# A hybrid encoder layer on four cores: one opening tensor for x and the first weights, own-token units ahead of the values, and other lending times for borrowed buffers

**Trace summary.** How to read it: one execution, slowest core, us unless ns; L and a number is a source line. 1 busy time by engine, 2 the same in 40 slices (tenths; PEclk the granted TensorE clock), 3 DMA queues, 4 the chain that set the end, 5 groups by cost and what they waited for, 6 DMA issues and landing times.

```text
span 672.4 us, 6485 instructions; the slowest of 8 cores (605.7 to 672.4 us)
## 1 busy us (share of the span) xinstructions
PE 606.1 (90%) x2818; PEld 269.0 (40%) x2818; DVE 109.7 (16%) x194; ACT 90.4 (13%) x152; POOL 6.0 (1%) x16
## 2 busy tenths in 40 slices
PE   6999999999998999999998999997788787787885
PEld 5868454458543334575532333322122122221221
DVE  4463735301202001121100100000000000000001
ACT  2023626012205112100001000000000000000000
POOL 0000000000000000000000000000000000000000
PEclk9999999989999999999999799999999999999999
DMA  7999535999899999999999999999999999999994
GB/s 283 420 420 367 217 125 224 423 417 420 337 411 421 421 423 420 421 420 420 421 421 420 422 421 423 419 421 422 421 421 422 420 422 422 420 421 422 422 421 177
DMA packets 37515, 262.36 MB, mean 390 GB/s; under 512 B 4200, under 2 KB 4208, under 8 KB 6384
## 3 DMA queue, kind: packets, MB, share of 16 engines
q1 hardware_dynamic: 36144, 256.71, 92.7%
q0 software_dynamic: 1056, 4.73, 1.8%
q10 hardware_dynamic: 288, 0.52, 0.2%
HBM read 261.41 MB, written 0.53 MB: 390 GB/s over the span
## 4 chain that ended last, share of the span: by engine, by line
PE 63%; DMA 33%; ACT 2%; DVE 0%; SPq 0%; issue 0%; DVEq 0%
PE ps L495 25%; DMA ring<-in_w_down 12%; DMA ring<-in_w_up 12%; PE ps L504 11%; PE ps L539 5%; DMA gla_area<-in_w_up 4%; DMA gla_area<-in_w_down 4%; PE ps L605 4%; PE ps L805 2%; PE ps L788 2%; PE ps L685 2%; PE ps L591 2%; PE ps L687 2%; PE ps L517 1%; PE ps L598 1%; DMA ring<-in_w_in 1%
## 5 line engine op out<-in xcount | busy, mean ns | idle before, releaser
L495 PE MATMUL ps<-ring,h 128*64 128x512 f32 x408 | 96.7, 609 | 13.5 <-DMA ring<-in_w_up 13.5
L504 PE MATMUL ps<-ring,gla_area 128*64 128x512 f32 x352 | 81.1, 598 | 8.7 <-DMA ring<-in_w_down 6.6
L495 PE MATMUL ps<-ring,gla_area 128*64 128x512 f32 x256 | 58.8, 598 | 3.3 <-DMA ring<-in_w_down 2.7
L495 PEld LDWEIGHTS ps<-ring,h 128*64 128x64 f32 x408 | 27.4, 138 | 78.4 <-issue 50.0
L504 PEld LDWEIGHTS ps<-ring,gla_area 128*64 128x64 f32 x352 | 23.5, 136 | 60.8 <-issue 39.3
L1379 DVE TENSOR_SCALAR stage<-ps,stat 128x512 f32<-128x512 f32 x8 | 6.0, 750 | 247.6 <-PE ps L495 247.6
L1093 ACT ACTIVATE gla_area<-ps 128x512 f32<-128x512 f32 x8 | 4.8, 597 | 259.4 <-PE ps L517 259.4
L539 PE MATMUL ps<-h_all,ring 128*128 128x256 f32 x128 | 31.6, 409 | 3.5 <-DMA ring<-in_w_in 3.5
L495 PEld LDWEIGHTS ps<-ring,gla_area 128*64 128x64 f32 x256 | 17.0, 136 | 37.7 <-issue 28.7
L504 PE MATMUL ps<-gla_area 128*64 128x512 f32 x120 | 27.4, 597 | 2.9 <-DMA gla_area<-in_w_down 2.2
L539 PEld LDWEIGHTS ps<-h_all,ring 128*128 128x128 f32 x128 | 26.1, 206 | 9.0 <-issue 5.1
(11 more groups left out here) (252 smaller groups left out, 534.2 us busy)
## 6 DMA issues: line engine op xcount, KB each, us to landing
ring<-in_w_up SPq DMA_DIRECT2D x39, 1024.0 KB, 27.1
ring<-in_w_down SPq DMA_DIRECT2D x32, 1024.0 KB, 27.3
ring<-in_w_in SPq DMA_DIRECT2D x28, 1024.0 KB, 14.0
ring<-in_xk SPq DMA_DIRECT2D x13, 1024.0 KB, 21.4
gla_area<-in_w_down SPq DMA_DIRECT2D x13, 1024.0 KB, 27.2
ring<-in_xq SPq DMA_DIRECT2D x12, 1024.0 KB, 14.5
ring<-in_xv SPq DMA_DIRECT2D x12, 1024.0 KB, 23.3
ring<-in_w_out SPq DMA_DIRECT2D x11, 1024.0 KB, 20.7
```

Of the source, the lines that this page charges most:

```text
L495: mm = pe.matmul(ps[c * TOK:(c + 1) * TOK, bank, :], rows(kk), slot(s)[:, HALF * kk + c, :], start=start and kk == 0, stop=stop and kk == ...
L504: mm = pe.matmul(ps[c * TOK:(c + 1) * TOK, Y_BANK[k] + b, :], rows, slot(s)[:, HALF * b + c, :], start=start, stop=stop, tile_position=(0, ...
```

**Starting point.**

| | us |
|---|---|
| median of 3 runs | 674.21 (673.86 to 674.57) |
| the profiled execution | 674.37, span of its slowest core 672.4 |
| TensorE matmul busy | 606.1 (90%) |
| VectorE busy / ScalarE busy | 109.7 / 90.4 |
| bytes moved | 262.36 MB, mean 390 GB/s |
| chain that ended last | TensorE 63%, DMA 33%, ScalarE 2% |

**Computes.**

```python
h = rmsnorm(x, norm_mix_pre)                    # x: 256 tokens x 2048
aq, ak, av, bq, bk, bv, bg, zf, zb, cx, cy = split(h @ w_in)
oa = windowed_gqa(aq, ak, av, rel_bias, attn_sink)
ob = gla_mixer(bq, bk, bv, bg, zf, zb, ...)     # gated linear attention, both directions
oc = rglru_mixer(cx, cy, ...)                   # convolution, gates, linear recurrence
x = x + rmsnorm(concat(oa, ob, oc) @ w_out, norm_mix_post)
h = rmsnorm(x, norm_x_pre)
memn = rmsnorm(mem, norm_mem)
x = x + rmsnorm(cross_attention(h, memn, xq, xk, xv, xo), norm_x_post)
h = rmsnorm(x, norm_ff_pre)
x = x + rmsnorm(square(relu(h @ w_up)) @ w_down, norm_ff_post)
```

**Change tried.** x's first part (512 of its 2048 features, for all tokens) and the first `w_in` slot, which came as two and three transfers on two queues behind `early`, come as two transfers of one new tensor `opening`: the gain `norm_mix_pre`, then half of x's part and half of the slot, then the other halves. They are issued first, ahead of `early`, and SyncE issues both. The first slot is read from there, in `lru_area`, and so takes no ring buffer. On TensorE the units aq and cy/bg come ahead of bv (the slot order goes cx, bq, aq, cy/bg, bv, ak), and the state, pair and output products of the linear attention move in among bv's and ak's slots. The lending times change with it: one half of `h_all` is no longer lent before `xv`, the other half from the last ak slot until ten slots into `xq`; the buffers in `gla_area` now wait for the mixer's output product. ScalarE and VectorE have the same operations in another order.

```diff
-N_EARLY = _columns(EARLY, (("norm_mix_pre", KC), ("wz", KC * 2 * RANK), ("lru_lambda", 8), ("conv_w", 16),
+N_EARLY = _columns(EARLY, (("wz", KC * 2 * RANK), ("lru_lambda", 8), ("conv_w", 16),
...
-S_CX, S_BQ, S_BV, S_AQ, S_CB, S_AK = 0, 4, 8, 12, 20, 28
+S_CX, S_BQ, S_AQ, S_CB, S_BV, S_AK = 0, 4, 8, 16, 24, 28
...
-BUFFERS = RING + 10
-SPANS = [(b, 0, len(SLOTS)) for b in range(RING)] + [(GATES_BUFFER, S_BV + 4, len(SLOTS)), (LRU_KEPT, S_AQ + 4, len(SLOTS))]
-SPANS += [(b, S_AQ + 4, FIRST["w_out"] + 4) for b in LRU_LENT] + [(b, S_AK + 2 * (half + 1), FIRST["xq"]) for half, b in enumerate(H_LENT)]
-
-SPANS += [(CTX_LENT, S_CB + 7, FIRST["xv"])] + [(b, S_CB + 7, len(SLOTS)) for b in GLA_FREED]
+
+FIRST_BUFFER = RING + 10
+BUFFERS = RING + 11
+SPANS = [(FIRST_BUFFER, 0, 1)] + [(b, 0, len(SLOTS)) for b in range(RING)] + [(GATES_BUFFER, S_CB + 5, len(SLOTS)), (LRU_KEPT, S_CB + 6, len(SLOTS))]
+SPANS += [(b, S_CB + 4, FIRST["w_out"] + 4) for b in LRU_LENT] + [(H_LENT[1], S_AK + 4, FIRST["xq"] + 10)]
+SPANS += [(CTX_LENT, S_AK + 2, FIRST["xv"])] + [(b, S_AK + 2, len(SLOTS)) for b in GLA_FREED]
...
 def place_slots():
-    free = [(after, b, end) for b, after, end in SPANS]
+    free = [(after, b if b < FIRST_BUFFER else -1, end) for b, after, end in SPANS]
     fills, places = [0] * BUFFERS, []
     for s in range(len(SLOTS)):
         free = [f for f in free if s < f[2]]
         after, b, end = min(free)
         free.remove((after, b, end))
+        b %= BUFFERS
         fills[b] += 1
         places.append((b, fills[b], after))
         free.append((s + 1, b, end))
...
-        x_raw, x_sq = (v[:, 0:KC * SEQ].rearrange("p (k n) -> p k n", k=KC) for v in (lru_area, gla_area))
+        x_sq = gla_area[:, 0:KC * SEQ].rearrange("p (k n) -> p k n", k=KC)
+
+        area = Area(lru_area)
+        mix_gain = area.take(KC)
+        opening = lru_area[:, 0:KC + HALF * (SEQ + NB)], lru_area[:, KC + HALF * (SEQ + NB):KC + 2 * HALF * (SEQ + NB)]
+        (x_a, w_a), (x_b, w_b) = ((area.take(HALF, SEQ), area.take(HALF, NB)) for _ in range(2))
+        x_rest = area.take(KC - KPS, SEQ)
...
+        def x_chunk(kc):
+            return x_rest[:, kc - KPS, :] if kc >= KPS else (x_a, x_b)[kc // HALF][:, kc % HALF, :]
...
-                return (0, 3)[u]
+                return (1, 0)[u]
...
-        S_ps, o_ps, o_ssq_ps = banks(2, B_HEADS, B_VAL), banks(1, B_HEADS, TOK), ps[:, 2, 0:B_HEADS * TOK]
+        S_ps, o_ps, o_ssq_ps = banks(1, B_HEADS, B_VAL), banks(0, B_HEADS, TOK), ps[:, 1, 0:B_HEADS * TOK]
...
+                if b in (CTX_LENT, *GLA_FREED) and s < FIRST["xq"]:
+
+                    sp.wait_ge(o_mm, 1)
...
-            def load_x(i):
-                sp.dma_start(x_raw[:, 4 * i:4 * i + 4, :].rearrange("p k n -> p (k n)"), t["x"][i]).then_inc(x_landed[i], 16)
-
-
+
+            for half in range(2):
+                sp.dma_start(opening[half], t["opening"][:, half * opening[0].shape[1]:][:, 0:opening[half].shape[1]]).then_inc(opened[half], 16)
             sp.dma_start(early[:, :], t["early"]).then_inc(early_landed, 16)
-            whole = slot(0).rearrange("p c n -> p (c n)")
-            for c in range(2):
-                sp.dma_start(slot(0)[:, c, :], t["w_in"][0][:, c * NB:(c + 1) * NB]).then_inc(first_chunks[c], 16)
-            sp.dma_start(whole[:, 2 * NB:], t["w_in"][0][:, 2 * NB:]).then_inc(landed[PLACES[0][0]], 16)
             for i in range(1, 4):
-                load_x(i)
+                sp.dma_start(x_rest[:, KPS * (i - 1):KPS * i, :].rearrange("p k n -> p (k n)"), t["x"][i - 1]).then_inc(x_landed[i], 16)
                 load_slot(i)
...
+                if s0 == 0 and kc < KPS:
+                    return (w_a, w_b)[kc // HALF][:, kc % HALF, :]
...
-                    if kc < 2:
-                        pe.wait_ge(first_chunks[kc], 16)
                     if kc == 2:
                         pe.wait_ge(xg_ready, 2)
-                    if kc == 2 or kc % 4 == 0 and i > 0:
+                    if kc % 4 == 0 and i > 0:
...
+            unit(U_AQ, own_h)
             pe.wait_ge(la_ready, 1)
-            values(0)
-            values(1)
-
             pe.wait_ge(gate_sig, 2)
             end_decays((0, 1))
             pe.matmul(side_ps[:, 0, 0, :], after_m, la[:, 0, 0, :], start=True, stop=False)
@@ -637,45 +646,29 @@
             pe.matmul(side_ps[:, 1, 0, :], before_m, la[:, 0, 1, :], start=True, stop=True)
             pe.matmul(side_ps[:, 1, 1, :], ones[:, :], la[:, 0, 1, :], start=True, stop=False)
             pe.matmul(side_ps[:, 1, 1, :], before_m, la[:, 1, 1, :], start=False, stop=True).then_inc(side_mm, 1)
-            values(2)
+            pe.wait_ge(bqk_ready, 1)
+            unit(U_CB, own_h, range(0, 4))
             pe.wait_ge(ed_ready, 1)
             end_decays((2, 3))
             pe.wait_ge(side_ready, 1)
             gates(1, 0)
             pe.wait_ge(ed_ready, 2)
             gates(1, 1)
-            values(3)
-
-
-            pe.wait_ge(bqk_ready, 1)
-            unit(U_AQ, own_h, range(0, 4))
-            pe.wait_ge(ktilde_ready, 1)
-            pe.wait_ge(bv_ready, 1)
-            for hd in range(B_HEADS):
-                for tok in range(TT):
-                    mm = pe.matmul(S_ps[:, hd, :], k_tilde[:, tok, hd, :], v_tok[:, tok, hd * B_VAL:(hd + 1) * B_VAL], start=(tok == 0), stop=(tok == TT - 1))
-            mm.then_inc(S_mm, 1)
-            unit(U_AQ, own_h, range(4, 8))
-
+            unit(U_CB, own_h, range(4, 8))
+            turn(U_AQ)
+
+
+            values(0)
+            values(1)
             pe.wait_ge(gate_sig, 4)
             pe.wait_ge(qp_ready, 1)
             for hd in range(B_HEADS):
                 for lv in range(ENTRIES):
                     mm = pe.matmul(pair_ps[:, hd, lv * TOK:(lv + 1) * TOK], kp[:, hd, lv, :], qp[:, hd, lv, :], start=True, stop=True, tile_position=(0, OWN1))
             mm.then_inc(pair_mm, 1)
-            turn(U_AQ)
-
-
-            unit(U_CB, own_h, range(0, 6))
-            pe.wait_ge(qa_ready, 1)
-            pe.wait_ge(S_ready, 1)
-            pe.wait_ge(pair_ready, 1)
-            for hd in range(B_HEADS):
-                pe.matmul(o_ps[:, hd, :], S[:, hd, :], q_end[:, hd, :], start=True, stop=False)
-                mm = pe.matmul(o_ps[:, hd, :], v_tok[OWN1:P, 1, hd * B_VAL:(hd + 1) * B_VAL], at_own[OWN1:P, hd, :], start=False, stop=True,
-                               tile_position=(OWN1, 0))
-            mm.then_inc(o_mm, 1)
-            unit(U_CB, own_h, range(6, 8))
+            turn(U_CB)
+            values(2)
+            values(3)
 
             def keys_and_values(i):
                 arrive(S_AK + i)
@@ -687,12 +680,28 @@
                         mm = pe.matmul(v_ps[tok], h_all[:, kc, tok * P:(tok + 1) * P], w[:, A_KV * A_DIM:], start=start, stop=stop)
                 mm.then_inc(slots_used, 1)
 
+            pe.wait_ge(pair_ready, 1)
             keys_and_values(0)
-            turn(U_CB)
+            pe.wait_ge(qa_ready, 1)
+            pe.wait_ge(ktilde_ready, 1)
+            pe.wait_ge(bv_ready, 1)
+            for hd in range(B_HEADS):
+                for tok in range(TT):
+                    mm = pe.matmul(S_ps[:, hd, :], k_tilde[:, tok, hd, :], v_tok[:, tok, hd * B_VAL:(hd + 1) * B_VAL], start=(tok == 0), stop=(tok == TT - 1))
+            mm.then_inc(S_mm, 1)
+            keys_and_values(1)
+
+            pe.wait_ge(cy_ready, 1)
+            pe.wait_ge(S_ready, 1)
+            for hd in range(B_HEADS):
+                pe.matmul(o_ps[:, hd, :], S[:, hd, :], q_end[:, hd, :], start=True, stop=False)
+                mm = pe.matmul(o_ps[:, hd, :], v_tok[OWN1:P, 1, hd * B_VAL:(hd + 1) * B_VAL], at_own[OWN1:P, hd, :], start=False, stop=True,
+                               tile_position=(OWN1, 0))
+            mm.then_inc(o_mm, 1)
+            keys_and_values(2)
             pe.wait_ge(o_squared, 1)
             pe.matmul(o_ssq_ps, ones[:, :], o_sq.rearrange("p a n -> p (a n)"), start=True, stop=True).then_inc(o_ssq, 1)
-            for i in range(1, 4):
-                keys_and_values(i)
+            keys_and_values(3)
...
-                act.dma_start(x_raw[:, 2 * c:2 * c + 2, :].rearrange("p k n -> p (k n)"), t["x"][0][:, 2 * c * SEQ:2 * (c + 1) * SEQ]) \
-                    .then_inc((x_first, x_landed[0])[c], 16)
-            act.wait_ge(x_first, 16)
             for i in range(4):
-                act.wait_ge(x_landed[i], 16)
-                nc.scalar.activation(x_sq[:, 4 * i:4 * i + 4, :], x_raw[:, 4 * i:4 * i + 4, :], ACT.Square).then_inc(x_squared, 1)
+                if i == 0:
+                    for half, v in enumerate((x_a, x_b)):
+                        act.wait_ge(opened[half], 16)
+                        ins = nc.scalar.activation(x_sq[:, HALF * half:HALF * (half + 1), :], v, ACT.Square)
+                else:
+                    act.wait_ge(x_landed[i], 16)
+                    ins = nc.scalar.activation(x_sq[:, KPS * i:KPS * (i + 1), :], x_rest[:, KPS * (i - 1):KPS * i, :], ACT.Square)
```

(72 more changed lines are left out.)

**Effect.** Change in run time: -0.95%.

| | us |
|---|---|
| before, median of 4 runs | 674.05 (673.86 to 674.57) |
| changed, median of 4 runs | 667.22 (667.21 to 669.35) |
| ratio of the runs | 0.9905, 95% interval 0.9885 to 0.9926 |

The change takes 6.8 us, 0.95%. The profiled execution of the changed kernel was the slowest of its four, 669.35 us, with a span of 667.2 us; it shows less of the gain than the median does.

A forecast was written before the change was run, and what follows sets the result against it. The prediction took TensorE as the limit until the buffers are last full at 177 to 186 us, then transfers at 421 GB/s. 4 + 3.5 = 7.5 us less gave 666.7; 0.7 given back made 667.4 us, range 664.0 to 672.0.

The forecast's parts named there:

- the start: Layer's opening: an earlier first matmul and no wait inside the first slot, together about 4 us less, passed on whole.
- TensorE is the limit until the last full time and the DMA engines after it: Whole kernel: TensorE limits until the buffers are last full at 177 to 186 us, then transfers at 2.5 us a slot.
- the first matmul comes 1.2 us sooner: Layer's opening: TensorE's first matmul, which waits 5.99 us for weights, was to come 1.2 us sooner.
- the 2.95 us inside the first slot: First slot, 10.05 us against 7.10 for a later one: the extra 2.95 us were taken as waits that go.
- the new order only moves the stall: Mixer: landed slots at the last full time depend on TensorE's progress and buffer count; the order itself gains nothing.
- one more buffer is worth a slot, 2.5 us: Last full time, 177 to 186 us: one more buffer returns one slot's transfer, 2.5 us.
- The sum for lending and order together: 177 to 186 us: 2.5 us for one more buffer and up to 1 us more, 3.5 us in all.
- The 0.7 us given back for new waits of TensorE: Mixer: 0.7 us added back to the forecast for waits that the new order may bring.
- The feared loss behind the moved state and output products: Among ak slots: buffers behind the output product come free late, 8 us lost, about 676 us; slower had chance 0.07.

**Why the time came out as predicted, and which steps did not hold.**

The measured time, 667.22 us, is all but the predicted 667.4 us. That is in part luck: the start was put 3 us too high, the new order at nothing, and a fall of TensorE's clock, which the prediction did not reckon with, came at a better time than before.

**The main cause.** From about 188 us on, when the buffers have been full for the last time, the transfers run without a break at 421 GB/s, and from about 336 us on TensorE waits for them. So the kernel ends earlier by as much transfer time as it is ahead at that point. By 202 us the changed kernel has moved 71.41 MB on the mean core against 69.00: a lead of 5.7 us, in an execution that was the slowest of its four. By the medians it ends 6.8 us earlier. Two things besides the start make the lead, and each stops short without the other: the new order gives the transfers time to fill the buffers, and the later lending gives room for more slots at the last full time. Alone, the opening took 1.1 us off; opening and new order, without the lent half of `h_all`, 4.3 us; all three 6.8 us. Opening and later lending in the old order took 3.8 us.

**What the clock adds.** Besides a fall at about 370 us that every core has in every kernel, TensorE's granted clock falls to 0.50 for about 3.5 us between 139 and 211 us, on some cores and not on others. Where it falls before the last full time, TensorE uses the slots later and the core moves less. MB moved by 202 us, mean of the cores of each kind (their number in brackets):

| kernel | cores without the fall | cores with it |
|---|---|---|
| before | 69.67 (1) | 68.77 (3) |
| with the opening alone | 70.24 (2) | 69.27 (2) |
| with the later lending of `h_all` alone | 70.70 (1) | 69.79 (3) |
| with opening and later lending in the old order | 70.84 (1) | 70.58 (3) |
| changed, half of `h_all` not lent | 71.00 (4) | none |
| changed | 71.91 (2) | 70.91 (2) |

The cores with the fall have moved 0.9 to 1.0 MB less, 2.1 to 2.4 us, and only 0.6 us less where the transfers never pause. Not all of that is the fall, which costs TensorE 1.7 us (the same twelve products take 4.38 us instead of 2.70): these cores also leave the first slot 0.5 to 0.9 us later, by its slow pace. The kernel's time is that of its slowest core, and in each of 25 further executions of the kernel before this was a core with a mean clock of 0.992 or less; its cores at 0.991 and less spanned 671.3 us in the mean, those at 0.993 and more 669.1. In the changed kernel's three executions at 667.2 us all cores spanned 663.5 to 665.2 us, near the 664.3 of the profiled core without the fall; the profiled cores with it took 666.3 and 667.2. From 669.1 to 664.3 are 4.8 us, so I estimate that some 2 of the 6.8 us come from the clock, mostly from the fall no longer standing ahead of the last full time. When it fell in executions without a profile is not known. In the profiles of the four kernels in the old order it came before 202 us on 11 of 16 cores; in those of the four in the new order (the changed one, without the lent half, with an early stall put back, with a longer warm-up) on 3 of 16. Why is not shown.

**That TensorE is the limit until the last full time and the DMA engines after it: right.** TensorE has no idle time between 8.9 and 207 us in the kernel before. From 118 to 151 us the lead does not change, between 151 and 188 us, where the buffers are full, it falls from 14.1 to 5.7 us, and after that it stays within 0.6 us.

**That the first matmul comes 1.2 us sooner: right, 1.45 us on the slowest cores and 1.1 us in the mean of the four.** That this shift is passed on whole fits: the kernel with the opening alone was 1.1 us faster, interval 0.4 to 1.7 us. (The 5.99 us of the old chain's first row are the transfer; TensorE, at its warm-up until 5.42 us, was idle for 3.46 us.)

**That the 2.95 us inside the first slot are waits and go: wrong.** The start was put at 4 us and gave 1.1. The first slot, 10.05 us against 7.10 for a later one, still took 10.22 us in the changed kernel, although its weights and x were in place. In both kernels the slot's first instructions are slower than later ones. By operation and shape, changed kernel, in 12 to 13 us and then 15 to 16 us (the numbers behind the bar are busy us and mean ns of one, then idle us before it):

```profile
L548 PE MATMUL ps<-h_all,lru_area 128*128 128x256 f32 x4 | 1.9, 634 | 0.0
```

```profile
L548 PE MATMUL ps<-h_all,lru_area 128*128 128x256 f32 x7 | 1.7, 379 | 0.0
```

There is no idle time before them, so there was nothing to wait for. With four more warm-up products ahead of it, and no data sooner, the first slot took 7.17, 7.34, 7.65 and 9.14 us on the four cores, against 8.76 to 10.22: the extra time is the slow pace. The row that would have told this apart was in the old trace as well: it has 634 ns in 12 to 13 us and 394 ns in 15 to 16 us. A piece of the chain that is longer than its equals is a wait only if the engine is idle in it.

**That the new order only moves the stall: half right, and mis-sized.** Right was that an early full queue is not a gain in itself. Of 16.6 us of lead at 94 us, 5.7 are left at 202 us, and a stall put back at 85 to 94 us cost nothing: that kernel took 666.69 us against 673.49 of before. Wrong was that the landed slots at the last full time depend on TensorE's progress and the buffers alone. That holds only if the transfers reach the limit that the buffers set. In the kernel before they reached it just barely: from 118 to 202 us it moved 34.06 MB where 84 us at 0.421 allow 35.4, so only 3.1 us of pauses were left to win there. With the old order and the later lending the transfers ran through this stretch without a pause, at 420 GB/s, and the kernel took 669.95 us against 673.78, 3.8 us less; the new order with them gives 6.8. So the order is worth 3.0 us there by the medians (the intervals of the two ratios leave 1 to 4 us), and 2.5 us between cores whose clock did not fall, where the prediction had nothing for it. The buffers allow both kernels the same at the last full time, so this is the time to fill them: the lead at 118 us is 14.0 against 1.0 us. That the lead at 118 us is what counts, and not the one at 94, is read from these two traces; no run took it away alone.

**That one more buffer is worth a slot, 2.5 us: right.** The lending alone, in the kernel before, took 2.1 us off (interval 1.2 to 2.8). On top of opening and new order it is worth the difference of 6.8 and 4.3 us, 2.5 us. The sum for lending and order together was put at 3.5 us and is 5.7 by the medians. Between cores without the fall of the clock it is 1.67 MB, 4.0 us, so by this count most of what was missing in this term came with the clock.

**The 0.7 us given back for new waits of TensorE were not needed.** Its chain from 7.4 to 205.9 us has no gap, and the memory had landed when it was wanted: the first wait after w_out is for ScalarE in both kernels. The feared loss behind the moved state and output products did not come.

So the sum was 4 + 3.5 - 0.7 and should have been 1.1 + 5.7. Not tried was the new order with the old lending of the two `lru_area` buffers; how much of what the order gives without the lent half of `h_all` (3.2 us by the medians, 1.8 between cores without the fall) belongs to the two other slots that these buffers then hold stays open.

**What to carry to other kernels.**

In a streaming kernel count the bytes moved up to the end of the last stretch in which the buffers are full: that lead, over the rate, is what the end moves by, and it is the smaller of two limits, what the buffers can hold then and what the transfers had time to bring. Ask of each change which of the two binds, and what the other one allows; here the opening with either gave 3.8 to 4.3 us, with both 6.8. Compare cores that are alike in granted clock before the last such stretch, or a fall of the clock is booked as transfers. And before a long first piece is booked as a wait, look at its mean time per instruction and the idle time before it, on every core.

**What the runs showed of the hardware.**

TensorE's first layer matmuls run at a slower pace, 634 ns against 379 ns for the same shape. TensorE had worked on the warm-up for 2.5 us, from about 3 us on, and then been idle for 2.0 to 2.3 us in the changed kernel and 3.2 to 3.5 us in the kernel before. When the pace changes differs between the cores of one execution: at 12 to 15 us in the kernel before, at 11 to 14 us in the changed one. With nine warm-up products the idle time was 0.1 to 0.5 us; three cores had the fast pace by 9 us, the fourth at about 11.6 us. The rows of that fourth core in 12 to 13 us:

```profile
L548 PE MATMUL ps<-h_all,lru_area 128*128 128x256 f32 x7 | 1.7, 381 | 0.0
```

The granted clock in the windows of 0 to 17 us is 1.00 in both kernels, the 2.4 GHz level, so that column does not show the slow pace; only the time per instruction does. But 634 ns is what the same shape takes where the column does show the lower level. On the changed kernel's slowest core, window 158 to 160 us, granted clock 0.50 (1.2 GHz):

```profile
158.00:160.00 2.00, 2.00 (x6) 1.55 (x6) 0.00 (x0) 0.42 (x1) 0.00 (x0) 0.50 0.94 332
```

```profile
L680 PE MATMUL ps<-ring,h_all 128*128 128x256 f32 x4 | 1.9, 634 | 0.0
```

In the same window a core at 1.00 takes 379 ns. So the first slot's pace is that of the lower level. The Trainium skill ("TensorE: Matmul & The Clock Gate", Part 1: The HAM clock gate) says that the array's clock is at half rate, 1.2 GHz, by default and that activity releases it to 2.4 GHz. The two paces and the earlier change with a filled gap agree with that; that the clock column reads 1.00 in this stretch does not.

One wait at the head of SyncE's queue holds all behind it. The first of the `lru_area` slots waits for the recurrence, and so do the ring slots queued after it. SyncE's waits in 90 to 120 us of the changed kernel (us in total, times, longest):

```profile
SPq L428 <- DVE gla_area L1286: 20.9, 1, 20.9
```

This is the pause of 100 to 118 us (92 GB/s). The Trainium skill ("DMA: Bandwidth & Descriptors", Anatomy of one DMA — SWDGE (gpsimd) path) says that a semaphore wait is done by the issuing sequencer before it hands the transfer on; the trace agrees, with the 20.9 us standing on SyncE's sequencer. With a stall of the transfers put in at 85 to 94 us the pause at 102 to 117 us shrank to about 4 us and the time stayed, so here a pause at that place cost nothing that showed at the end.
